# The second full attention by channel with scaled probabilities, and a new order of ScalarE's and VectorE's work in both full attentions

## What was changed

The second branch is now computed as the first: probabilities scaled before the transposes, output left by channel, no folding matmuls and no transposes of y. Its units are ordered by pairs of query blocks of one head, its probabilities lie in the same three buffers, and it runs with the lag that the first branch had. In both branches ScalarE does the exp of a step first and its scalings by twos in odd steps; VectorE adds a pair's two parts one step later, GpSimd multiplies it into the gates two steps later, and VectorE's order of sums and rests differs between odd and even steps. For the second branch GpSimd's scalings come after its splitting of the second merge weight tile. The transposes of each full attention take banks 4 and 5 from a cycle of their own.

```diff
 # TensorE: dense_attention(b)
-                    for s, begun, paired, tiles_of in dense_steps(b):
-                        for st in tiles_of(s - 6) if not later else []:
-                            pe.wait_ge(o_freed_dve[l], units[s - 6]["o_count"])
-                            y_transposes(next(y), yn[:, st % 2, :])
+                    for s, begun, paired in dense_steps(b):
...
-                        if not later and paired(s - 4):
-
-                            pair = (s - 4) // 2
-                            pe.wait_ge(pair_emptied[l], pair + 1)
-                            for e, v in enumerate(pair_units(pair)):
-                                inc(pe.matmul(units[v]["o"], pair_out[:, pair % 2, e * P:(e + 1) * P],
-                                              fold[:, :], start=True, stop=True), pv_done[l])
-                        if begun(s - 2 - later):
-                            transposes_part(s - 2 - later, 1)
-                        if paired(s - 3 - later):
+                        first_turned = [x for x in turned_in(b, s) if x != (0, s - 2) or s % 2 == 0]
+                        for part, x in first_turned:
+                            if begun(x):
+                                transposes_part(x, part)
+                        if paired(s - 4):
...
-                        if begun(s - 1 - later):
-                            transposes_part(s - 1 - later, 0)
+                        if s % 2 and begun(s - 2):
+                            transposes_part(s - 2, 0)
 # with
+        def turned_in(b, s):
+
+            return (1, s - 3), (0, s - 2)
 # ScalarE
-                            if later and begun(s - 2):
-                                x, c = s - 2, (s - 2) % U_MAX
-                                act.wait_ge(sums_set[l], x + 1)
-                                some = units[x]["prob"][:, 0:HALF]
-                                inc(act.activation(some, some, ACT.Copy, scale=rs[:, c:c + 1]), first_scaled[l])
                             if begun(s - 1):
                                 exps(s - 1, u0)
-                            if begun(s - 2 - later):
-                                high_part(s - 2 - later, 1)
...
-                            if begun(s - 1 - later):
-                                high_part(s - 1 - later, 0)
+                            if s % 2:
+                                if begun(s - 2):
+                                    first_scale(s - 2)
+                                if begun(s - 3):
+                                    high_part(s - 3, 1)
+                                if begun(s - 1):
+                                    first_scale(s - 1)
+                                if begun(s - 4):
+                                    pair_half((s - 4) // 2)
+                            elif begun(s - 3):
+                                high_part(s - 3, 1)
+                            if begun(s - 2):
+                                high_part(s - 2, 0)
 # VectorE
-                        if later and begun(s - 1):
-                            sum_inverse(s - 1)
-                        if paired(s - 5):
-                            if later:
-                                pair_added((s - 5) // 2)
-                            else:
-                                pair_outputs(s - 6)
-                        if begun(s - 2 - later):
-                            rest_part(s - 2 - later, 1)
-                        if begun(s - 1 - later):
-                            rest_part(s - 1 - later, 0)
+                        if s % 2:
+                            if begun(s - 1):
+                                sum_inverse(s - 1)
+                            if begun(s - 3):
+                                rest_part(s - 3, 1)
+                            if begun(s - 6) and s != u1 + 5:
+                                pair_added((s - 6) // 2)
+                        else:
+                            if begun(s - 3):
+                                rest_part(s - 3, 1)
+                            if begun(s - 1):
+                                sum_inverse(s - 1)
+                            if s == u1 + 4:
+                                pair_added((s - 5) // 2)
+                        if begun(s - 2):
+                            rest_part(s - 2, 0)
 # GpSimd
+                    if t == branches[1]["merge_tiles"][1]:
+                        attention_rows(branches[1], iter(()))
```

More of the change, by code:

```diff
@@ L16 @@
 from contextlib import ExitStack
+import itertools
 import numpy as np
@@ L389, in build, with tgroup, t_bank @@
         t_counts = {"dve": 0, "act": 0}
-        def tgroup(who):
+        tbanks, tbank_before, tbank_used = [], [], {}
+        def tgroup(who, bank=None):
+            g = len(tgroups)
+            bank = 4 + g % 2 if bank is None else bank
             t_counts[who] += 1
             tgroups.append((who, t_counts[who]))
-            return len(tgroups) - 1
+            tbanks.append(bank)
+            tbank_before.append(tbank_used.get(bank))
+            tbank_used[bank] = g
+            return g
+        def t_bank(g):
+            return tbanks[g]
         def wait_tbank(eng, g, l):
-            if g >= 2:
-                who, n = tgroups[g - 2]
+            if tbank_before[g] is not None:
+                who, n = tgroups[tbank_before[g]]
                 eng.wait_ge((t_freed_dve if who == "dve" else t_freed_act)[l], n)
@@ L421, in unit @@
                 u["o"] = ps[:, 6 + s // 2 % 2, (s % 2 + 4) * HD:(s % 2 + 5) * HD]
-                if "q_rest" in more:
-                    u["prob"] = a_probs[s % 3]
+                u["prob"] = a_probs[s % 3]
             o_counts[who] += 1
@@ L458, in build @@
                 u0 = len(units)
[L459 to L464, removed]
+                for st, h, e in ((a, b, c) for a in range(0, ST, 2) for b in range(HEADS) for c in range(2)):
+                    kv = h // 2
+                    unit(bq_stack[:, h, (st + e) * P:(st + e + 1) * P], bk_stack[:, kv, 0, :], None,
+                         plain_chunks(lambda j: vb[j][:, kv, :]), "dve", st=st + e, head=h,
+                         k_rest=bk_stack[:, kv, 1, :])
                 b["passes"].append(dict(tiles=t, units=(u0, len(units))))
@@ L585, in paired @@
                 return u0 <= s < u1 and s % 2 == 1
-            def tiles_of(s):
-                count, more = divmod(s + 1 - u0, HEADS)
-                return range(count - 1, count) if begun(s) and more == 0 else range(0)
             for s in range(u0, u1 + 6):
-                yield s, begun, paired, tiles_of
-        LATER = (1, 0)
+                yield s, begun, paired
         def product_rows(pair):
@@ L611, in gated_last @@
             return units[2 * pair]["st"] == ST - 2
+        for b in branches[:2]:
+            b["t_ring"] = itertools.cycle((4, 5))
+        def turned_in(b, s):
+            return (1, s - 3), (0, s - 2)
         def plan_dense(b):
-            y = []
-            later = LATER[b["n"]]
-            for s, begun, paired, tiles_of in dense_steps(b):
-                if not later:
-                    y += [tgroup("dve") for _ in tiles_of(s - 6)]
-                for part, x in ((1, s - 2 - later), (0, s - 1 - later)):
+            for s, begun, paired in dense_steps(b):
+                for part, x in turned_in(b, s):
                     if begun(x):
-                        units[x]["groups"].append((tgroup("dve"), units[x]["chunks"][4 * part:4 * part + 4]))
-            return y
+                        units[x]["groups"].append((tgroup("dve", next(b["t_ring"])), units[x]["chunks"][4 * part:4 * part + 4]))
+            return []
         def rows_order(i):
@@ L746, in build @@
         c_u1 = branches[2]["passes"][-1]["units"][1]
-        b_u0 = branches[1]["span"][0]
         def values_done(s):
-            return s + 1 - b_u0
+            return s + 1 - c_u0
         pg_unit = [s for s, u in enumerate(units) if u["bias"] is not None for _ in u["groups"]]
@@ L994, in value_transposes @@
                     for i, wi in enumerate(idx):
-                        ins = pe.transpose(ps[0:rows, 4 + g % 2, i * P:(i + 1) * P],
+                        ins = pe.transpose(ps[0:rows, t_bank(g), i * P:(i + 1) * P],
                                            window_tokens(p["windows"][wi], STRIDES[p["g"]] if "g" in p else 1),
@@ L1162, in transposes @@
                         for i, (m, c0, _) in enumerate(chunks):
-                            ins = pe.transpose(ps[0:m, 4 + g % 2, i * P:(i + 1) * P],
+                            ins = pe.transpose(ps[0:m, t_bank(g), i * P:(i + 1) * P],
                                                units[s]["prob"][:, c0:c0 + m], ident[:, :])
@@ L1209, in dense_attention @@
                     u0, u1 = b["span"]
-                    y = iter(b["y"])
-                    later = LATER[b["n"]]
-                    for s, begun, paired, tiles_of in dense_steps(b):
```

(104 more changed lines are left out.)

26 lines of the change are left out of this document (12 added, 14 removed).

## What the kernel has to compute

```python
def dense_attention(q, k, v):            # 8 blocks of 128 queries
    logits = jnp.einsum("bqkgd,bskd->bkgqs", q_blk, k).astype(jnp.float32) * scale
    p = jax.nn.softmax(logits, axis=-1).astype(v.dtype)
    return jnp.einsum("bkgqs,bskd->bqkgd", p, v)

for l in range(DEPTH):
    ...
    y_a = dense_attention(q_a[:, :, :, None, :], k_a, kv[..., MLA_NOPE:])
    y_b = dense_attention(q_b.reshape(b, s, GQA_KV_HEADS, g_gqa, HEAD_DIM), k_b, v_b)
    ...
    y = jnp.concatenate([y_a, y_b, y_c, y_d], axis=-1) * jax.nn.silu(gate_path)
    branch = jnp.einsum("bsnc,ncd->bsnd", y.reshape(b, s, N_BRANCH, BRANCH_W), w_branch[l])
    x = x + jnp.sum(gates * branch, axis=2) @ w_out[l]
```

## Where the time went without the edit

| | before |
|---|---|
| time, median of 3 runs | 2694.71 us (2693.75 to 2695.38) |
| profiled execution, its time | 2694.94 us |
| profiled execution, its span | 2693.1 us |
| TensorE (PE) busy | 2639.2 us, 98% |
| VectorE (DVE) busy | 1293.0 us, 48% |
| ScalarE (ACT) busy | 1041.6 us, 39% |
| GpSimd (POOL) busy | 893.0 us, 33% |
| chain of waits, share of TensorE | 90% |

### Its profile

One profiled execution on the slowest core, in us unless ns is written; L12 is line 12 of the kernel. 1 busy time (PEld: TensorE's weight loads), 2 busy tenths in 40 slices (PEclk: granted clock), 3 DMA queues, 4 the chain that ended last, 5 costly groups with the idle time before them and its releaser, 6 DMA issues.

```text
span 2693.1 us, 36416 instructions
## 1 busy us (share of the span) xinstructions
PE 2639.2 (98%) x13804; PEld 2213.6 (82%) x13804; DVE 1293.0 (48%) x2703; ACT 1041.6 (39%) x2142; POOL 893.0 (33%) x634
## 2 busy tenths in 40 slices
PE   9999999999999999999999999999999999999998
PEld 7788788878888878888887878788888888888887
DVE  5673467522444365533346735585234343555323
ACT  4583116511444525521226821174024445355111
POOL 3373420033433341223324624201333342322232
PEclk9999999999999999999999999999999999999999
DMA  6001110021111231111420011100211113211122
GB/s 195 16 9 36 51 36 20 1 63 47 43 47 43 69 91 40 40 40 57 145 68 13 4 47 40 46 11 10 61 45 46 48 43 95 65 40 30 50 103 93
DMA packets 201416, 138.04 MB, mean 51 GB/s; under 512 B 20968, under 2 KB 187496, under 8 KB 201208
## 3 DMA queue, kind: packets, MB, share of 16 engines
q1 hardware_dynamic: 186236, 129.14, 16.9%
q10 hardware_dynamic: 15008, 6.56, 0.9%
HBM read 120.77 MB, written 19.10 MB: 52 GB/s over the span
## 4 chain that ended last, share of the span: by engine, by line
PE 90%; DVE 4%; ACT 4%; issue 1%; POOL 0%; DMA 0%; ACTq 0%; POOLq 0%; DVEq 0%; SPq 0%
PE ps L974 25%; PE ps L937 10%; PE ps L939 10%; PE ps L938 10%; PE ps L1251 5%; PE ps L1178 4%; PE ps L1204 3%; PE ps L1040 3%; PE ps L1042 3%; PE ps L1041 3%; PE ps L1151 3%; PE ps L1152 2%; PE ps L1163 2%; ACT prob L1606 1%; PE ps L1495 1%
## 5 line engine op out<-in xcount | busy, mean ns | idle before, releaser
L2475 POOL CAST wh<-wraw 128x1024 fp32r<-128x1024 f32 (+3 forms) x148 | 167.3, 1130 | 1531.2 <-PE ps L939 758.0
L937 PE MATMUL ps<-xh,wh 128*128 128x512 f32 x1072 | 420.2, 392 | 2.2 <-ACT pt_split L1833 2.2
L939 PE MATMUL ps<-xh,wl 128*128 128x512 f32 x1072 | 417.4, 389 | 0.0
L938 PE MATMUL ps<-xl,wh 128*128 128x512 f32 x1072 | 417.1, 389 | 0.0
L2477 POOL TENSOR_TENSOR wl<-wraw,wh 128x1024 fp32r<-128x1024 f32 (+3 forms) x148 | 389.3, 2630 | 11.9
L974 PE MATMUL ps<-xh,wh 128*128 128x512 f32 x912 | 373.1, 409 | 2.6 <-DVE yl L2097 1.1
L974 PE MATMUL ps<-xh,wl 128*128 128x512 f32 x912 | 363.5, 399 | 0.0
L974 PE MATMUL ps<-xl,wh 128*128 128x512 f32 x912 | 362.7, 398 | 0.0
L1661 ACT ACTIVATE gs<-ps 128x512 f32<-128x512 f32 x96 | 57.0, 598 | 518.5 <-PE ps L939 515.2
L937 PEld LDWEIGHTS ps<-xh,wh 128*128 128x128 f32 x1072 | 201.3, 188 | 43.7 <-ACT pt_split L1833 3.0
L939 PEld LDWEIGHTS ps<-xh,wl 128*128 128x128 f32 x1072 | 201.2, 188 | 42.3
(11 more groups left out here) (315 smaller groups left out, 5217.8 us busy)
## 6 DMA issues: line engine op xcount, KB each, us to landing
wraw<-in_w_in_dram SPq DMA_DIRECT2D x128, 512.0 KB, 3.9
acc<-in_x_dram SPq DMA_DIRECT2D x16, 512.0 KB, 7.4
wraw<-in_w_branch_dram SPq DMA_DIRECT2D x64, 128.0 KB, 3.9
wraw<-in_w_out_dram SPq DMA_DIRECT2D x16, 512.0 KB, 3.5
dil_out<-cst ACTq DMA_DIRECT2D x96, 66.0 KB, 1.6
toep<-toep_row SPq DMA_DIRECT2D x16, 256.0 KB
xres<-acc SPq DMA_DIRECT2D x8, 512.0 KB, 2.6
acc<-xres SPq DMA_DIRECT2D x8, 512.0 KB, 7.9
```

Source lines behind the costliest of these rows:

```text
L937: pe.matmul(dst, ah, bh, start=i == 0, stop=False)
L938: pe.matmul(dst, ah, bl, start=False, stop=False)
L939: last = pe.matmul(dst, al, bh, start=False, stop=i == len(ks) - 1)
L2475: inc(pool.tensor_copy(high, raw), w_hi[l])
```

## On the chip

Faster: a run takes 0.89% less time than it did.

| | before | after |
|---|---|---|
| time, median of 5 runs | 2694.71 us (2693.75 to 2695.38) | 2670.93 us (2669.48 to 2672.69) |
| ratio, 95% interval | | 0.9911 (0.9898 to 0.9925) |
| profiled execution, its time | 2694.94 us | 2669.48 us |
| profiled execution, its span | 2693.1 us | 2667.6 us |
| TensorE busy | 2639.2 us | 2611.5 us |

The kernel is 23.8 us faster by the medians, and 25.5 between the two profiled executions. To see where, the start of the same matmul is compared in the two traces, at points between the attentions. The shift is the start after less the start before; a step's gain is the difference of two shifts.

A forecast was written before the change was run, and what follows sets the result against it. The prediction took TensorE to bound the kernel nearly everywhere, with 90% of the chain of waits. Its terms, 17 - 3 - 2 + 2, came to about 14 us less, 2680 us, with a range of 2668 to 2693.

The forecast's parts named there:

- the change of the second branch: Second attention, both layers: 17 us removed from TensorE, less 3 us for new waits and 2 us for lag and late start.
- the removed folds and transposes of y: Second attention: four folding matmuls a pair, 12.5 us, and two transposes per y tile, 4.6 us, all on the chain.
- the second branch would come to 5.9 us a pair: Second attention: 6.43 us a pair less 0.53 of removed TensorE work, leaving ScalarE only some 0.3 us.
- new waits: Second attention: TensorE waiting on emptied transpose banks, an estimated 3 us taken off the gain.
- a longer lag and a late start of GpSimd: Second attention's stage: an extra step of lag and GpSimd starting late there, 2 us taken off the gain.
- ScalarE is occupied for 5.6 us of a pair: First attention before: ScalarE idled 9.4 us in nine pairs over 60 us, so occupied about 5.6 of 6.7 us.
- exps first may shorten waits: First attention: TensorE's order unchanged, its waits perhaps shorter with exps first, an estimated 2 us gained over both layers.
- Its way to the other side: Both attentions: TensorE waits for a free bank, 0.4 us in 64 pairs, 26 us, giving 2703 us; chance of slower 0.08.

## Review

### Why the prediction was right in its direction and range and wrong in its parts

A pair is two units of an attention, and its period the time from one run of 16 product matmuls to the next. The main cause of the 23.8 us: the new orders of ScalarE and VectorE, together, shorten loops that run through all three engines. With the old orders of ScalarE, VectorE and GpSimd put back, and the second attention still by channel, the kernel took 2701.98 us, 6.7 more than before, where the changed kernel took 23.8 less. With ScalarE's old order alone it took 2692.97, with VectorE's old order and GpSimd's lag alone 2696.43, against 2695.33 of before: either one gives back nearly all of the gain.

- Direction, total and range. It said 2680 us, 14 less, within 2668 to 2693; measured were 2670.93, 23.8 less, 1.7 times the forecast. That this lies in the range is in part luck: the change of the second branch was put at 12 us less and without the new orders cost 6.7 more; the new orders were put at 2 us less and gave about 30. Two errors of 19 and 28 us had opposite signs.
- It said that the removed folds and transposes of y all stand on the chain, together 17 us. This step failed. A piece on the chain is worth its length only if no other loop is nearly as long, and here one was. In the second attention before, in four of six longer pairs, the chain ran through ScalarE's copy of the transposes, VectorE's rest, a multiplication of y into the gates (0.33 us), the maximum and the next rest, 6.62 us around; without that multiplication this is an estimated 6.29, where TensorE's own shorter pairs took 6.24. With the old orders the change also puts a scaling of 0.71 us ahead of the exp into a loop through ScalarE. With these matmuls removed and the old orders kept, a pair of the second attention took 6.77 us against 6.43 before: the removal alone, with what it brings, is a loss.
- It said that the second branch would come to 5.9 us a pair, and took 3 us in all off the gain for new waits. Measured were 6.21 a pair, which is 0.31 more, about 10 us over 32 pairs. The stage gained 5.0 us in each layer, 10.0 in both, against the 12 that the terms of that branch come to; 26 steady pairs at 0.22 us less give 5.7 of it, and the other 4.3 came outside these pairs, for which the prediction had taken 2 us off (a longer lag and a late start of GpSimd). So that 10.0 is near 12 is in part luck as well. The wait that sets the 6.21 is a loop: transposes, ScalarE's copy, VectorE's rest, maximum, next rest, transposes, product. An added reduction of 0.33 us in that loop lengthened the pair by 0.33.
- It said that ScalarE is occupied for 5.6 us of a pair, which leaves it 0.3 of 5.9. The count was too low, and load was the wrong measure. ScalarE was busy for 59.12 of 70 us in the first branch before, 5.85 us a pair, and is busy for 77.59 of 80 us in the second now, 6.02 a pair, more than the whole 5.9 that was forecast for it. Yet its load does not set the pace: leaving out half of its scalings' columns took it to 72.04 of 80 us and brought nothing clear of noise, 2670.56 us, still 6.21 a pair. The Trainium skill, "Perfetto Trace Analysis", Identifying the Most-Contended Engine, says to take the engine of highest occupancy as the bottleneck and to optimize it first, with TensorE judged by its arithmetic rate and its weight loads instead. The loads took 64.34 of 80 us here. By that page, ScalarE would have been the one here; the measurement differs, and it decides.
- It said that in the first branch exps first may shorten waits, 2 us over both layers. This is the term that was mis-sized most: the first branch gained 16.3 us, and 14.5 of them behind the first product, where the granted clock was 1.00 in both traces. The rows showed ScalarE idle for 9.4 us ahead of nine copies, and that idle time was read as room. It was the sign of a loop: the scaling and the exp behind that copy held back TensorE's next logits, and the pair took 6.93 us where TensorE's own work, after, runs in 6.45. Exps first is not by itself what shortens it: with one scaling in each step behind the exp, a pair took 7.23. A second slip added to it: the period was taken as 6.7 from nine pairs counted in a window of 60 us, while starts of product runs give 6.93.
- Its way to the other side was that two scalings in one odd step hold back ScalarE's copies. The runs showed the reverse: with exps first but one scaling in each step the kernel took 2713.66 us, 18.3 more than before, where two in odd steps took 23.8 less.

No run has the new orders with the second branch computed as before, so what they would give without the channel form is open there.

### What to carry to other kernels

In a software pipeline over several engines, an instruction that waits in order makes everything behind it late. Idle time of an engine just ahead of such a wait need not be room: look at what stands behind it, and whether TensorE waits for that. Add up each loop (one turn from a piece of work back to itself in the next round) instead of each engine's load alone, and look for a second loop of nearly the same length: here it stood in the chain of the kernel before, a few pieces away from the rows that were read. Work that is ready early, as the second scaling here, can go into the wait.

### What was not expected of the hardware

Nothing of the instructions' own cost: a scaling took 0.72 to 0.73 us, GpSimd's 1.56 to 1.57, a rest 0.68 to 0.69 before and after. The granted clock was 1.00 in the steady stretches; in the trace of before it fell to 0.50 once at the head of each first attention, and in that of after it did not. The first attention's third pair took 7.24 us in place of 6.45, and the chain there goes through GpSimd's splitting of a weight tile (1.30 us) between two of its scalings; no run here moved that work.
